# The last four down pieces summed in banks of their own, and one piece sent as 120 and 8 rows

### What does this kernel compute?

```python
for l in range(DEPTH):
    h = _rmsnorm(x, norm_mix[l])
    z = h @ w_in[l]                      # q | k | v | pool channels
    a = _window_sink_attention(q, k, v, attn_sink[l], bias)
    m = _multiscale_pool(p, pool_w[l], pool_scale[l])
    x = x + jnp.concatenate([a, m], axis=-1) @ w_o[l]
    h = _rmsnorm(x, norm_ffn[l])
    x = x + (jax.nn.silu(h @ w_gate[l]) * (h @ w_up[l])) @ w_down[l]
return _rmsnorm(x, norm_final)
```

### What does the change do?

The last four down pieces, not the last two, are summed in b[0] and b[1]; the identity product that adds the copied sums of b[2] comes behind the first of the four. The piece three ahead of the last is sent as two transfers, of rows 0 to 119 and of rows 120 to 127. In the first layer TensorE waits for the low halves product by product, and some waits there are dropped or replaced.

```diff
+FIFTEEN = (LAST - 3,)
+FIRST_ROWS = P // 16 * 15
+FRESH = 4
...
+                if n in FIFTEEN:
+                    sp.dma_start(piece(n)[0:FIRST_ROWS], source[0:FIRST_ROWS]).then_inc(loaded[buffer_of(n)], 16)
+                    sp.dma_start(piece(n)[FIRST_ROWS:], source[FIRST_ROWS:]).then_inc(last_rows_loaded, 16)
+                    continue
...
-            v.wait_ge(piece_done, LAST - 1)
+            v.wait_ge(piece_done, LAST - FRESH + 1)
             v.tensor_copy(y, b[2]).then_inc(sums_copied, 1)
...
-            def ready(n):
-                pe.wait_ge(lo_dve, pieces_split(n))
-                pe.wait_ge(lo_pool, pieces_split(n))
+            def low_ready(n, first, end):
+                if first == 0:
+                    pe.wait_ge(lo_dve, pieces_split(n))
+                if first <= LO_DVE < end:
+                    pe.wait_ge(lo_pool, pieces_split(n))
...
+                    if n in FIFTEEN:
+                        pe.wait_ge(last_rows_loaded, 16 * (FIFTEEN.index(n) + 1))
...
-            def accumulate_last_two(k0):
+            def accumulate_fresh(k0):
                 into_ranges = [(0, EARLY, b[0][:, 0:EARLY]), (EARLY, BANK, b[1][:, 0:BANK - EARLY])]
-                for k in range(2):
-                    if k:
-                        pe.wait_ge(second_tile_loaded, 16)
-                    else:
-                        arrived(LAST - 1)
-                    for first, end, into in into_ranges:
-                        for h in range(2):
-                            at = (2 * k + h) * BANK
-                            mm = pe.matmul(into[h * CH:(h + 1) * CH, :], act_own[:, k0 + k, :], piece(LAST - 1)[:, at + first:at + end],
-                                           start=k == 0, stop=False)
-                mm.then_inc(piece_done, 1)
-                pe.wait_ge(sums_copied, 1)
-                for first, end, into in into_ranges:
-                    pe.matmul(into, ident[:, :], y[:, first:end], start=False, stop=False)
+                for n in range(LAST - FRESH + 1, LAST):
+                    arrived(n)
+                    for k in range(2):
+                        if k and n == LAST - 1:
+                            pe.wait_ge(second_tile_loaded, 16)
+                        for first, end, into in into_ranges:
+                            for h in range(2):
+                                at = (2 * k + h) * BANK
+                                mm = pe.matmul(into[h * CH:(h + 1) * CH, :], act_own[:, k0 + k, :], piece(n)[:, at + first:at + end],
+                                               start=k == 0 and n == LAST - FRESH + 1, stop=False)
+                    mm.then_inc(piece_done, 1)
+                    k0 += 2
+                    if n == LAST - FRESH + 1:
+                        pe.wait_ge(sums_copied, 1)
+                        for first, end, into in into_ranges:
+                            pe.matmul(into, ident[:, :], y[:, first:end], start=False, stop=False)
...
-                pe.wait_ge(ones_set, 1)
...
-                pe.wait_ge(kvp_scaled, l + 1)
-                if l == 0:
-                    pe.wait_ge(previous_scaled, 1)
-                    pe.wait_ge(older_added, 1)
-                    pe.wait_ge(bias_ready, 4)
+                pe.wait_ge(older_added, 1)
+                pe.wait_ge(previous_scaled, 1)
...
-                pe.wait_ge(p2_scaled, l + 1)
...
-                    pe.wait_ge(act_ready, l * UNITS + u + 1)
-                    if u >= 2:
-                        pe.wait_ge(act_split, l * UNITS + u - 1)
+                    pe.wait_ge(act_ready, u + 1)
```

More of the change, by code:

```diff
@@ L288, in build @@
         second_tile_loaded = sem("second_tile_loaded")
+        last_rows_loaded = sem("last_rows_loaded")
         hi_ready = sem("hi_ready")
@@ L906, in products @@
                     for k in range(k0, k1):
+                        if right is w_lo and bank is into:
+                            low_ready(n, (k - k0) * width, (k - k0 + 1) * width)
                         mm = pe.matmul(bank, left[:, k, at], right[:, split_at(n), (k - k0) * width:(k - k0 + 1) * width],
@@ L917, in project @@
                 if older is None:
-                    ready(n)
                     products(into, x_hi, pair, w_lo)
@@ L945, in accumulate @@
                             product(n, k0, h, k, left, w_hi, first=first and left is a_hi)
-                ready(n)
                 for h in range(2):
                     for k in range(2):
+                        low_ready(n, (2 * h + k) * BANK, (2 * h + k + 1) * BANK)
                         mm = product(n, k0, h, k, a_hi, w_lo, last=last)
@@ L1012, in accumulate_down @@
                 for k in range(2):
-                    mm = down_products(n, k0, k, b[2], 0, BANK, 2 * k * BANK, stop=k == 1 and n == LAST - 2)
+                    mm = down_products(n, k0, k, b[2], 0, BANK, 2 * k * BANK, stop=k == 1 and n == LAST - FRESH)
                 mm.then_inc(piece_done, 1)
-            def accumulate_last_two(k0):
+            def accumulate_fresh(k0):
                 into_ranges = [(0, EARLY, b[0][:, 0:EARLY]), (EARLY, BANK, b[1][:, 0:BANK - EARLY])]
-                for k in range(2):
-                    if k:
-                        pe.wait_ge(second_tile_loaded, 16)
-                    else:
-                        arrived(LAST - 1)
-                    for first, end, into in into_ranges:
-                        for h in range(2):
-                            at = (2 * k + h) * BANK
-                            mm = pe.matmul(into[h * CH:(h + 1) * CH, :], act_own[:, k0 + k, :], piece(LAST - 1)[:, at + first:at + end],
-                                           start=k == 0, stop=False)
-                mm.then_inc(piece_done, 1)
-                pe.wait_ge(sums_copied, 1)
-                for first, end, into in into_ranges:
-                    pe.matmul(into, ident[:, :], y[:, first:end], start=False, stop=False)
+                for n in range(LAST - FRESH + 1, LAST):
[14 more added lines that the diff above has]
+                            pe.matmul(into, ident[:, :], y[:, first:end], start=False, stop=False)
                 for part, (first, end) in enumerate(zip((0,) + LAST_ENDS, LAST_ENDS)):
@@ L1037, in accumulate_last_two @@
                     for k in range(2):
-                        mm = down_products(LAST, k0 + 2, k, into, first, end, 4 * first + 2 * k * (end - first), stop=k == 1 and end >= EARLY)
+                        mm = down_products(LAST, k0, k, into, first, end, 4 * first + 2 * k * (end - first), stop=k == 1 and end >= EARLY)
                     if end >= EARLY:
@@ L1107, in second_layer @@
                 pe.matmul(b[2], ident[:, :], x_halves, start=True, stop=False)
-                for i in range(N_DN - 2):
+                for i in range(N_DN - FRESH):
                     if i == 1:
@@ L1118, in second_layer @@
                 pe.wait_ge(own_act_ready, UNITS)
-                accumulate_last_two(2 * (N_DN - 2))
+                accumulate_fresh(2 * (N_DN - FRESH))
                 pe.wait_ge(early_squared, 1)
```

### Where does the old version spend its time?

How to read it: one execution, slowest core, us unless ns; L and a number is a source line. 1 busy time by engine, 2 the same in 40 slices (tenths; PEclk the granted TensorE clock), 3 DMA queues, 4 the chain that set the end, 5 groups by cost and what they waited for, 6 DMA issues and landing times.

```text
span 279.5 us, 3128 instructions; the slowest of 8 cores (276.9 to 279.5 us)
## 1 busy us (share of the span) xinstructions
PE 253.9 (91%) x1211; PEld 161.6 (58%) x1211; DVE 141.1 (50%) x165; ACT 127.5 (46%) x172; POOL 109.1 (39%) x49
## 2 busy tenths in 40 slices
PE   5699789989999999998999999988999999985783
PEld 5688674648888888886877646422444434331132
DVE  0697719457899999995899610312001111100001
ACT  2565439738887887874962200641421212130002
POOL 1298202263999999995899400000000000000000
PEclk9999999999999999999999999999999999999999
DMA  7999999999999999999999999999999999999941
GB/s 180 331 295 370 340 324 327 349 337 356 345 338 347 327 335 352 344 332 332 342 348 335 351 335 352 328 322 362 335 347 337 341 339 346 321 345 340 312 163 40
DMA packets 13394, 90.14 MB, mean 323 GB/s; under 512 B 1650, under 2 KB 1778, under 8 KB 2884
## 3 DMA queue, kind: packets, MB, share of 16 engines
q1 hardware_dynamic: 13156, 89.79, 95.3%
q10 hardware_dynamic: 224, 0.16, 0.2%
HBM read 89.67 MB, written 0.26 MB: 322 GB/s over the span
## 4 chain that ended last, share of the span: by engine, by line
PE 55%; DVE 22%; DMA 14%; POOL 4%; ACT 3%; issue 1%; SPq 1%; ACTq 0%
PE banks L981 15%; DVE w_lo L672 15%; DMA raw<-in_w_dn 11%; PE banks L935 10%; PE banks L907 7%; PE banks L962 5%; PE banks L990 4%; PE banks L1095 3%; DMA raw<-in_w_in 3%; PE banks L999 3%; POOL xT_squares L658 2%; POOL w_lo L649 2%; DVE x_and_work L856 2%; ACT w_hi L477 1%; DVE x_and_work L854 1%
## 5 line engine op out<-in xcount | busy, mean ns | idle before, releaser
L649 POOL TENSOR_TENSOR w_lo<-raw,w_hi 128x640 fp32r<-128x640 f32 x38 | 101.9, 2714 | 47.0 <-ACT w_hi L477 47.0
L672 DVE TENSOR_TENSOR w_lo<-raw,w_hi 128x1408 fp32r<-128x1408 f32 x38 | 86.2, 2297 | 9.8 <-ACT w_hi L477 9.6
L477 ACT ACTIVATE w_hi<-raw 128x2048 fp32r<-128x2048 f32 x38 | 72.1, 1914 | 11.0 <-DMA raw<-in_w_in 4.9
L907 PE MATMUL banks<-w_hi,x_hi 128*128 128x512 f32 (+1 forms) x128 | 34.7, 396 | 2.9 <-ACT w_hi L477 2.2
L907 PE MATMUL banks<-w_lo,x_hi 128*128 128x512 f32 (+1 forms) x128 | 31.8, 377 | 0.0
L907 PE MATMUL banks<-w_hi,x_lo 128*128 128x512 f32 (+1 forms) x112 | 29.9, 391 | 0.0
L907 PEld LDWEIGHTS banks<-w_hi,x_hi 128*128 128x128 f32 x128 | 22.8, 195 | 7.0 <-ACT w_hi L477 2.4
L838 DVE TENSOR_TENSOR x_and_work<-banks,x_and_work 128x128 f32<-128x128 f32 x11 | 3.2, 292 | 46.1 <-ACT x_and_work L600 46.1
L907 PEld LDWEIGHTS banks<-w_lo,x_hi 128*128 128x128 f32 x128 | 23.0, 188 | 4.6
L981 PE MATMUL banks<-late,x_own 128*64 128x512 f32 x104 | 24.0, 599 | 1.0 <-DVE x_own L682 0.5
L907 PEld LDWEIGHTS banks<-w_hi,x_lo 128*128 128x128 f32 x112 | 21.1, 193 | 4.5
(11 more groups left out here) (167 smaller groups left out, 270.1 us busy)
## 6 DMA issues: line engine op xcount, KB each, us to landing
raw<-in_w_gu SPq DMA_DIRECT2D x31, 1024.0 KB, 13.1
raw<-in_w_dn SPq DMA_DIRECT2D x13, 1024.0 KB, 13.4
late<-in_w_gu SPq DMA_DIRECT2D x13, 1024.0 KB, 30.9
raw<-in_w_in SPq DMA_DIRECT2D x10, 1024.0 KB, 11.4
raw<-in_w_o SPq DMA_DIRECT2D x8, 1024.0 KB, 17.6
late<-in_w_dn SPq DMA_DIRECT2D x7, 1024.0 KB, 34.7
raw<-in_w_dn SPq DMA_DIRECT2D x2, 512.0 KB, 31.3
x_and_work<-in_xT SPq DMA_DIRECT2D x1, 768.0 KB, 5.8
```

The lines of the kernel that those rows point to most:

```text
L477: a.activation(w_hi[:, split_at(n), :], raw[:, buffer_of(n), :], ACT.Copy).then_inc(hi_ready, 1)
L649: g_.tensor_tensor(w_lo[:, split_at(n), LO_DVE:], raw[:, buffer_of(n), LO_DVE:], w_hi[:, split_at(n), LO_DVE:].bitcast(F32), ALU.subtract) ...
L672: v.tensor_tensor(w_lo[:, split_at(n), 0:LO_DVE], raw[:, buffer_of(n), 0:LO_DVE], w_hi[:, split_at(n), 0:LO_DVE].bitcast(F32), ALU.subtrac ...
L907: mm = pe.matmul(bank, left[:, k, at], right[:, split_at(n), (k - k0) * width:(k - k0 + 1) * width], start=start and k == 0, stop=stop and ...
```

### How fast was the old version?

| what | before |
|---|---|
| time, median of 3 runs (lowest to highest) | 295.64 us (295.08 to 297.92) |
| the profiled execution: its time, the span of its slowest core | 281.86 us, 279.5 us |
| spans of the 8 cores | 276.9 to 279.5 us |
| PE, DVE, ACT, POOL busy | 253.9, 141.1, 127.5, 109.1 us |
| moved by DMA | 90.14 MB, 323 GB/s in the mean |
| share of the 16 DMA engines taken by the main queue | 95.3% |
| TensorE's products of w_lo and x_hi in the first layer (x128): busy, idle before them | 31.8 us, 0.0 us |
| chain that ended last: PE, DVE, DMA | 55%, 22%, 14% |

### What was predicted before the run?

The last weights' landing and TensorE's remaining work were taken to bound the end; gains of 1.0 plus 1.4 us take 295.64 to 293.2 us, or 294.6 if the unloaded engine is not the straggler; range 291.5 to 295.4 us.

### Did it help?

New time over old: 1.0184, so slower.

The changed kernel is slower: the ratio to the kernel before is 1.0184, 95% interval 1.0111 to 1.0256. The medians of all runs, 295.29 us after and 294.73 us before, lie closer together because both hold runs that were disturbed by a lower clock on some cores; the ratio leaves those out and rests, after the change, on the two runs of 286.49 and 288.35 us.

The account below looks back on a forecast made before the run.

Parts of the forecast that it names:

- The identity product leaves the end, about 1.0 us: End of kernel: moving the 1.06 us identity product two pieces ahead, into TensorE's waiting time, saves about 1.0 us.
- the finer waits of the first layer: First layer: finer waits on the low halves give next to nothing, as TensorE hardly waits there.
- The 0.35 us that it charged for each finer piece: Three new steps near the end: finer pieces cost TensorE about 0.35 us each, inside its idle time.
- One engine has 64 KB less, which brings 1.4 us more: Late transfers: eight 8 KB rows off one engine; if it is the straggler, the end comes some 1.5 us (summed as 1.4) earlier.
- the straggler seen at 271 us before: Last transfers: one DMA engine still moving 25 GB/s from 271 to 272 us, holding back the last piece but one.
- The strongest way to the slower side: Eight rows sent apart fall whole on an already late engine, adding 2.6 us against 1.0 gained: 297.2 us.

### Why was the prediction wrong?

The prediction was 293.2 us from 295.64 us, about 0.8% faster, made of two gains. The change measured 1.84% slower (ratio 1.0184, 1.0111 to 1.0256).

The main cause is the split of one weight piece by rows. A transfer of rows 0 to 119 and one of rows 120 to 127, in place of one of 128 rows, made the DMA engines slow while they were shown as fully busy: 247 and 229 GB/s from 255 to 265 us on the slowest core, where the kernel before moved 359 and 309. From 255 to 260 us a row of 8 KB took 547 to 661 ns in the median of a core, where half of the rows had taken 309 ns or less. With the split alone, put into the kernel before, the time rose by 1.11% (1.0070 to 1.0152); with all of the change but the split it fell by 0.4% (ratio 0.996, 0.9940 to 0.9981).

- **The identity product leaves the end, about 1.0 us: right.** It was said that moving the 1.06 us product that adds the copied sums in front of the last two transfers' waits saves as much as the last piece's landing allows. With the piece left whole, the medians differ by 282.17 - 281.2 = 1.0 us, and the last transfer then sets the end, with 0.90 us of products behind it. This run also holds the finer waits of the first layer, of which the prediction expected next to nothing; they were not tried apart. The 0.35 us that it charged for each finer piece did not show: at full clock such a piece took 1.95 us, one in the old form 1.94 us. With the split the gain is lost again, because the last wait now stands ahead of the identity product (1.27 us in the chain after): the change with the piece in equal halves took 286.09 us, the split alone 285.65 us.
- **One engine has 64 KB less, which brings 1.4 us more: wrong, and this is the step that failed.** The prediction took 2.6 us of rows off one engine, by sending 120 rows over the other fifteen, and left the rate of those as it was. By the packet count the engine did go without rows (seven packets more on the main queue are those of 15 + 8 engines in place of 16), but from 255 to 260 us 69 to 95% of the 8 KB rows of a core took over 450 ns, against 14 to 21% before. Equal halves of the rows, with all sixteen engines at work, were slow too (265 and 243 GB/s), so the emptied engine was not even needed for the loss; two halves of the columns, all 128 rows in each, were not slow (305 and 331 GB/s). Whether the emptied engine was the straggler seen at 271 us before, no run shows.
- **The strongest way to the slower side was named with the wrong mechanism.** It had the eight rows fall whole on one late engine and add 2.6 us to it. What happened is a slowdown of most rows in flight over some ten microseconds.
- **What the slow stretch cost.** Three things make up the 6.5 us between the two slowest cores' spans (286.0 and 279.5 us). The last wait ends 0.8 us earlier. Behind it stand four pieces' products in place of one and a half: at near full clock, as in the run with 64 rows, they take 1.73 + 1.06 + 3.60 + 1.32 = 7.7 us, against 3.6 us before, 4.1 us more. And they ran at a lower clock: 10.9 us, 3.2 us more. Of these 3.2 us, 1.95 us fall on the first of the four pieces (3.68 us in place of 1.73). From 269 to 270 us the granted clock was 0.50, the lower of TensorE's two levels (1.2 GHz), after an engine that had worked 2.14 us of the five from 260 to 265 us. For that part the waits cost twice, once as waits and once as slower products behind them. The other 1.2 us were lost at about 0.81, which this core had already from 252 us on, at 333 GB/s, and cores 4 and 5 of the kernel before too; they are not shown to come from the split. On core 1, whose clock was 1.00 up to 260 us, the span grew from 279.5 to 284.4 us, by 4.9 us.

What the rows have to do with it is shown by a pair of runs that loaded 64 of the 128 rows of two pieces. With rows 0 to 63 the eight cores moved 165 to 214 GB/s from 255 to 260 us, with rows 32 to 95, as many bytes and packets, 301 to 338 GB/s, and the times were 283.03 and 278.26 us. Which rows are moved side by side sets the rate. A row took 609 to 762 ns in the median with rows 0 to 63, about twice the 309 ns with rows 32 to 95, as if two engines shared one way in. The Trainium skill, page "SBUF — State Buffer", section "Door 1: The DMA port swizzle", states why that may be: DMA writes through sixteen ports, each serving eight scattered partitions; partitions 0 to 63 lie on eight of the ports, and by its map 32 to 95 lie on all sixteen. Its page "DMA: Bandwidth & Descriptors", section "The descriptor swizzle", adds that a transfer of all 128 partitions gives each engine one port of its own. The pair of runs agrees with the first; with the second agree the runs in which every transfer near the end had all 128 rows, none of which had the slow stretch. How the 120 rows were dealt to their 15 engines no run here shows; that two engines then met at the same port is inferred from the pair, from the equal halves and from the doubled time of a row. The pair chose the rows in the source together with those in the buffer, so a conflict on the side of the source is not excluded by a run.

### What carries over to other kernels?

Cut a transfer by columns rather than by rows: here a cut by rows cost 1.1% by itself, while a cut by columns kept the rate (305 and 331 GB/s, one run). When balancing DMA engines, look at GB/s, or at the time of a row, beside the busy share: here the share stayed near 1.0 while the rate fell from 359 and 309 to 247 and 229 GB/s. And where several pieces wait in order, one late piece in front puts the work of all that landed behind it onto the end.

### What did the runs show of the hardware that was not expected?

- Sixty-four rows at the wrong place move at a lower rate than 128: from 255 to 260 us 165 to 214 GB/s with rows 0 to 63, 301 to 338 GB/s with rows 32 to 95, and 338 to 359 GB/s with all rows before, at a DMA share near 1.0 in all three.
- The slowdown reaches beyond the cut transfer. The pieces one and two places ahead of the cut one in the queue came late too: on the slowest core after, the piece four ahead of the last came at 264.95 us, against 261.31 us on the slowest core before, and the one five ahead at 259.77 us against 258.21 us. That engines which are ahead already write the cut piece beside those still at the piece before it is a reading that was not tested.
- The order of the two effects: with the split alone the rate had fallen to 226 to 279 GB/s from 255 to 260 us while the granted clock was still 1.00 on all eight cores; by 270 us it had fallen on each of them, on the slowest to 0.66. With the piece whole it was 1.00 on all of them until 270 us. The clock follows the waits.
